# Hybrid encoder layer on eight cores: attention's DMAs issued by SP, the diagonal's mask by a narrower value product, the next rows' sums of squares on DVE

## The chip, the cores and the metric

The kernel runs on the 8 cores of one Trainium2 chip. Each core takes one batch entry and does the same program; nothing passes between cores. The metric is the device time of the slowest core in microseconds. Engines are called PE (TensorE), DVE (VectorE), ACT (ScalarE), POOL (GpSimd) and SP (SyncE, which here only issues DMAs).

## What is computed

One trunk layer over a prompt of 4096 tokens and a sample of 64 tokens with 2048 cached positions. The parts that matter here:

```python
h = rmsnorm(x, norm1_g) * (1 + sc1) + sh1
u, v, c_q, c_kv, k_r = split(h @ w_in)            # u, v through gelu
y_a = u * (masked w_s applied over chunks of 128 of v + b_s)
q = mla_queries(c_q, ...)                         # 8 heads of 64 + 32 rotary
k, vv = mla_keys_values(rmsnorm(c_kv), krope)
mask = (k_pos // 64) <= (q_pos // 64)             # block-causal, chunks of 64
y_b = softmax(where(mask, q @ k.T * SCALE, -inf)) @ vv
x = x + g1 * (concat(y_a, y_b) @ w_out)
h2 = rmsnorm(x, norm2_g) * (1 + sc2) + sh2
x = x + g2 * ((silu(gate) * up) @ w_ffn_out)      # gate, up = split(h2 @ w_ffn_in)
```

## The kernel before

The program first computes the conditioning vectors and writes all weights as bfloat16 into scratch memory (to about 430 us). Then it goes through nine blocks of rows (`BL`): block 0 is the sample (64 rows), blocks 1 to 8 are 512 prompt rows each, in four tiles of 128 (`NT`).

A block n has two parts. In the first PE does the projections of block n, with the first FFN matmuls of block n-1 between them (`fill`). The second is attention. It runs over `NU = 8 * G` units (head h, group gi). In a prompt block a group is one tile of 128 keys: 4(n-1) past tiles, held in KH and VH, which are loaded per head (keys) and per pair of heads (values), and four diagonal tiles, held in KB and VB. A unit is: scores on PE (`scores`, L1044), exponential on ACT (`expo`, L1354), value product on PE (L1072). PE issues the scores two units ahead (`NLOOK`); exponentials go to four buffers in turn. A ones block beside the values gives the sum of the exponentials in the other 64 rows of the result, and at the end of a head DVE does a reciprocal (L1643) and a product (L1645) from one of two PSUM banks. Block 0 has three groups per head of up to eight tiles with 64 columns each.

For the diagonal tile j only the columns from 128 j on are computed, and the 64 late keys must not count for the first 64 of these columns: POOL zeroes that corner of the exponentials (`memset`, L785) and PE waits for it (`g_mz`).

Between the units stands other work, from a list that `b_entries` writes by hand and `b_places` spreads over the units by a cost per entry: the FFN output matmuls of block n-1 (`o`, L896, 176 of them in four passes of four chunks, added to rows in XO by DVE's `out_add`, L1524), the loads of the next block's rows (`xl`), their sums of squares and norms (`xs`), their transposes (`t1`, L838, and DVE's modulation, L1498), the reload of this block's rows (`xr`) and of x1 rows (`xo`). Each engine walks the list in its own program and takes from it what is its own.

ACT issues the attention's DMAs: ahead of the first exponential the block's keys and values to scratch (`store_kv`, L1186 and L1188: one store and four), then the next head's keys (`load_keys`, L1173) in unit 3 of a head and each second head its values (`load_values`, L1180), and the `xl`, `xo` and `xr` loads and the stores of y (L1368, L1203, L1232, L1213). Ahead of its exponentials it also waits until the last latent stores have landed. A sum of squares (`sum_in`, L1139) is one ACT activation with accumulation; POOL's `root_in` takes the root (L683, L686), DVE's `scale_in` (L1488) multiplies.

SP issues the weight loads (L491) into a ring FR of four slots, in the order of `ring_plan`; a slot is loaded again when PE has passed it. In attention these are the chunks of `w_ffn_out` (`ring_o`). At the head of a block it loads the projection weights.

After attention PE does the output projection (L1089), which waits for the last head's division, then the next block's u.

## Time and profile before

| | |
|---|---|
| median of 3 runs | 2852.16 us (2847.59 to 2941.95) |
| the profiled execution | 2849.58 us, span 2848.0 us on the slowest core (core 6; cores 2816.1 to 2848.0) |
| busy: PE, DVE, ACT, POOL | 2147.4, 893.2, 1122.8, 481.6 us |
| mean granted clock of PE on that core | 0.868 |
| DMA | 525.43 MB, 184 GB/s on the mean |

Busy time is the time in which an engine has an instruction at work. Matmuls are pipelined, so one lasts longer than the distance to the next. An idle stretch is put down to the engine or the DMA whose event ended it; "issue" is time in which the profile shows nothing waited for. A name such as "ps<-CH,VH" is output and inputs, and "L1072" a line of the kernel. A matmul's form "128*64" is the rows and columns of its weights. The granted clock is the share of TensorE's full clock of 2.4 GHz; its other level is 1.2 GHz.

### The profile page before, as it was taken

What the parts mean: (1) busy time and instruction counts of PE and PEld (TensorE: products, weight loads), DVE (VectorE), ACT (ScalarE), POOL (GpSimd) and SP (SyncE); (2) the same over time, 40 slices, a digit from 0 to 9 for tenths busy, and PEclk for the clock granted to TensorE, in tenths of its full rate; (3) what the DMA queues carried; (4) which work ended last, traced back from release to release, by engine and by line L of the source; (5) the groups of instructions that cost most, each with busy time, mean ns of one, the idle gap of its engine ahead of it and who ended that gap; (6) DMA issues with size and microseconds to landing.
All of it is one profiled execution on the core that took longest, in us unless ns stands there. A gap on an engine that the chain in (4) does not pass through costs nothing.

```text
span 2848.0 us, 36906 instructions; the slowest of 8 cores (2816.1 to 2848.0 us)
## 1 busy us (share of the span) xinstructions
PE 2147.4 (75%) x10991; PEld 1002.9 (35%) x10991; DVE 893.2 (31%) x1181; ACT 1122.8 (39%) x2069; POOL 481.6 (17%) x1013
## 2 busy tenths in 40 slices
PE   6800004356499889889998988898889898999899
PEld 1200002234244335334443443353435344443344
DVE  0115202223534433343334323332333223332221
ACT  0110232322223423443374247435742586258720
POOL 0000003305115104102400320041004100230000
PEclk9855556567799889999999999998999999999999
DMA  7578995454743853674576366536653656355444
GB/s 212 181 235 267 294 276 168 143 169 140 250 143 133 251 196 113 212 236 150 161 222 216 106 198 202 198 114 203 197 203 112 188 189 204 124 169 171 146 133 155
DMA packets 210633, 525.43 MB, mean 184 GB/s; under 512 B 57797, under 2 KB 111621, under 8 KB 202886
## 3 DMA queue, kind: packets, MB, share of 16 engines
q1 hardware_dynamic: 124618, 365.55, 40.5%
q10 hardware_dynamic: 85824, 157.52, 17.7%
q8 instruction: 98, 1.61, 0.2%
q14 instruction: 93, 0.76, 0.1%
HBM read 434.85 MB, written 88.15 MB: 184 GB/s over the span
## 4 chain that ended last, share of the span: by engine, by line
PE 63%; DMA 11%; DVE 6%; POOL 6%; issue 5%; ACT 4%; ACTq 4%; SPq 2%; DVEq 0%; POOLq 0%
PE ps L881 18%; PE ps L896 11%; PE ps L1072 8%; PE ps L1044 8%; PE ps L1089 5%; POOL ST L686 4%; DMA AT<-w_ffn_in 3%; PE ps L811 3%; DVE CH L1643 2%; PE ps L920 2%; PE ps L1026 2%; ACTq L1188 2%; DMA AT<-w_ffn_out 2%; PE ps L865 1%; SPq L491 1%
## 5 line engine op out<-in xcount | busy, mean ns | idle before, releaser
L1354 ACT ACTIVATE CH<-ps 128x512 bf16<-128x512 f32 (+3 forms) x1176 | 628.6, 560 | 289.5 <-PE ps L1044 175.8
L881 PE MATMUL ps<-HF,FR 128*128 128x512 bf16 (+1 forms) x3168 | 660.6, 366 | 18.7 <-DVE UT L1541 8.1
L896 PE MATMUL ps<-FR,AT 128*128 128x512 bf16 (+1 forms) x1452 | 490.0, 396 | 23.0 <-DVE HA L1498 18.6
L881 PEld LDWEIGHTS ps<-HF,FR 128*128 128x128 bf16 x3168 | 292.3, 100 | 347.3 <-issue 41.7
L1072 PE MATMUL ps<-CH,VH 128*128 128x512 bf16 (+1 forms) x1024 | 360.7, 373 | 57.6 <-ACT CH L1354 57.1
L1044 PE MATMUL ps<-QT,KH 96*128 96x512 bf16 (+1 forms) x1024 | 360.2, 377 | 43.5 <-DMA KH<-s_k_s 36.8
L1643 DVE RECIPROCAL CH<-ps 64x512 f32<-64x512 f32 (+1 forms) x72 | 219.2, 3044 | 459.1 <-PE ps L1072 458.3
L1161 ACT ACTIVATE SG<-ps 128x512 f32<-128x512 f32 (+1 forms) x198 | 110.0, 556 | 447.2 <-PE ps L881 439.9
L686 POOL TENSOR_TENSOR ST<-ST,CF 128x1 f32<-128x1 f32 (+5 forms) x181 | 244.4, 1350 | 27.1 <-POOL ST L683 0.4
L1509 DVE TENSOR_TENSOR AT<-ps,SG 128x512 bf16<-128x512 f32 (+1 forms) x198 | 126.4, 638 | 383.4 <-PE ps L881 372.8
L838 PE MATMUL ps<-CB,VG 64*128 64x64 bf16 x8 | 0.9, 225 | 305.3 <-DVE VG L1488 304.4
L683 POOL TENSOR_SCALAR ST<-ST 128x1 f32<-128x1 f32 (+5 forms) x181 | 43.9, 242 | 1080.6 <-ACT VG L1139 435.1
L896 PEld LDWEIGHTS ps<-FR,AT 128*128 128x128 bf16 (+1 forms) x1452 | 145.0, 102 | 198.4 <-issue 58.9
L785 POOL MEMSET CH<- 64x64 bf16 x256 | 38.7, 153 | 858.6 <-ACT CH L1354 854.9
L1072 PEld LDWEIGHTS ps<-CH,VH 128*128 128x128 bf16 x1024 | 97.5, 104 | 193.9 <-issue 105.6
L1044 PEld LDWEIGHTS ps<-QT,KH 96*128 96x128 bf16 x1024 | 96.4, 103 | 146.3 <-issue 60.1
L1072 PE MATMUL ps<-CH,VB 128*128 128x256 bf16 (+4 forms) x264 | 81.7, 311 | 47.6 <-POOL CH L785 44.6
L1089 PE MATMUL ps<-WC,UT 128*128 128x512 bf16 (+1 forms) x264 | 76.9, 418 | 45.3 <-DVE YB L1645 45.3
L838 PEld LDWEIGHTS ps<-CB,VG 64*128 64x128 bf16 x8 | 0.5, 107 | 307.1 <-issue 307.1
L1524 DVE TENSOR_TENSOR XO<-ps,XO 128x512 f32<-128x512 f32 (+1 forms) x66 | 45.5, 690 | 200.8 <-PE ps L896 200.7
L1026 PE MATMUL ps<-WC,HA 128*128 128x288 bf16 (+3 forms) x528 | 85.8, 318 | 0.0
L1128 ACT ACTIVATE CH<-FR 128x2816 bf16<-128x2816 f32 x8 | 20.0, 2541 | 158.6 <-DMA FR<-w_ffn_in 158.6
(153 smaller groups left out, 2116.9 us busy)
## 6 DMA issues: line engine op xcount, KB each, us to landing
FR<-s_ffn_in SPq DMA_DIRECT2D x99, 1024.0 KB, 5.2
FR<-s_ffn_out SPq DMA_DIRECT2D x64, 768.0 KB, 4.8
FR<-s_ffn_out SPq DMA_DIRECT2D x64, 640.0 KB, 5.1
CH<-x_p ACTq DMA_DIRECT2D x48, 512.0 KB, 5.9
WC<-s_wout SPq DMA_DIRECT2D x9, 2048.0 KB, 9.3
FR<-w_ada SPq DMA_DIRECT2D x11, 1536.0 KB, 8.7
XO<-y_p ACTq DMA_DIRECT2D x64, 256.0 KB, 5.7
y_p<-XO ACTq DMA_DIRECT2D x64, 256.0 KB, 4.3
```

The costliest lines, as they stand in the source:

```text
L686: e.tensor_tensor(out=ST(0, rows, o, (1, w)), in0=ST(0, rows, o, (1, w)), in1=CF(0, rows, C_MH, (1, w)), op=ALU.pow).then_inc(sem, 1)
L811: ins = e.matmul(PS[cb](0, 2, 0, (1, 512)), lhsT=CF(0, 128, C_SC + kc * 2, (1, 2)), rhs=t_(0, 128, o_ + cb * 512, (1, 512)), start=(kc == ...
L881: ins = e.matmul(PS[b](0, 128, 0, (1, B.NQ)), lhsT=FR(0, 128, base + (j % 2) * 2048 + kc * 256 + part * 128, (1, 128)), rhs=HF(0, 128, kc ...
L896: ins = e.matmul(PS[b](0, B.rows, 0, (1, 512)), lhsT=AT(0, 128, j * TB + tts[i] * B.rows, (1, B.rows)), rhs=FR(0, 128, base + (j - OCH[c][ ...
L1026: ins = e.matmul(PS[b](0, rows, 0, (1, w)), lhsT=HA(0, 128, kc * TB + s * rows, (1, rows)), rhs=WC(0, 128, wo + kc * w, (1, w)), start=(kc ...
L1044: ins = e.matmul(PS[b](0, rk, s_ * NQ + c0, (1, NQ - c0)), lhsT=keys(B, h, kt, rk), rhs=QT(0, 96, h * TB + c0, (1, NQ - c0)), start=True, ...
L1072: ins = e.matmul(PS[b](0, 128, c0, (1, NQ - c0)), lhsT=values(B, h, kt, rk), rhs=CHb(0, rk, pb + s_ * NQ + c0, (1, NQ - c0)), start=(gi == ...
L1089: ins = e.matmul(PS[b](0, rows, 0, (1, 512)), lhsT=src(0, 128, (g % 4) * TB + t * rows, (1, rows)), rhs=WC(0, 128, g * 1024 + half * 512, ...
L1161: e.activation(out=SG(0, 128, (j % 2) * 512, (1, B.NQ)), in_=PS[b](0, 128, 0, (1, B.NQ)), func=AF.Silu).then_inc(FREE[b], 1)
L1354: e.activation(out=CHb(0, rk, B_PT + ((B.u0 + u) % 4) * 512 + c0, (1, ncol)), in_=PS[b](0, rk, c0, (1, ncol)), func=AF.Exp, scale=SCALE).t ...
L1509: e.tensor_tensor(out=AT(0, 128, j * TB, (1, B.NQ)), in0=PS[b](0, 128, 0, (1, B.NQ)), in1=SG(0, 128, (j % 2) * 512, (1, B.NQ)), op=ALU.mul ...
L1643: e.reciprocal(out=rc, in_=PS[b](64 - y0, 64, 0, (1, NQ))).then_inc(S["v_rec"], 1)
```

## The change

Four things change together:

1. The DMAs of the attention stage are issued by SP. A new list `b_transfers` gives SP its entries with the unit from which each is due, sorted by it: the chunks of the FFN weights, the keys' and values' stores and loads, and the row loads and stores. SP has a wait ahead of each. The keys of the next head are due from unit 1 of a head. The next block's u and v weights are loaded after the attention list, ahead of the `xr` loads of tiles 2 and 3. Stores of the key cache of block 0, of latents and of x1, and the loads and stores at the end, stay on ACT.
2. The memset and its semaphore are gone. A diagonal value product is two matmuls: columns from 64 on of the diagonal part with all 128 keys, and the first 64 columns with the first 64 keys.
3. `sum_in` is on DVE: a product into SG and a reduction. POOL's root takes the factor 1/1024.
4. `xs` (sum) and the new `xn` (norm) are separate entries with no cost, at other places of the list; `xl` of tiles 2 and 3 comes earlier.

```diff
+    sums = [[("xs", t, 0), ("xs", t + 1, 0)] if nx else [] for t in (0, 2)]
+    norm = [[("xn", t, 0), ("xn", t + 1, 0)] if nx else [] for t in (0, 2)]
+    late = [("xr", t, 0) for t in range(min(2, BL[n].NT))] + [("t1", i, 0) for i in range(4) if nx]
     out = [("xl", 0, 0), ("xl", 1, 0)] if nx else []
-    out += o[0] + last[0] if o else []
-    out += [("xs", 0, 0), ("xs", 1, 0)] if nx else []
-    out += o[1] if o else []
+    if not o:
+        return out + sums[0] + norm[0] + [("xl", 2, 0), ("xl", 3, 0)] + sums[1] + norm[1] + late
+    out += o[0] + sums[0] + last[0] + norm[0] + o[1][:6]
     out += [("xl", 2, 0), ("xl", 3, 0)] if nx else []
...
+    out += o[1][6:] + last[1]
+    if len(o) == 2:
+        return out + sums[1] + norm[1] + late
+    out += o[2][:18] + sums[1] + o[2][18:] + norm[1] + last[2] + late + o[3] + last[3]
     return out
...
-    cost = [{"o": 1, "t1": 3, "xs": 3}.get(e[0], 0) for e in E]
+    cost = [{"o": 1, "t1": 3}.get(e[0], 0) for e in E]
...
+def b_transfers(n):
+    B, at = BL[n], {}
+    for u in range(B.NU):
+        for kind, a, z in BE[n][u]:
+            at[kind, a] = u
+            if kind == "o":
+                at["o", a, z[0]] = u
+    out = [(1, "kv", 0)] if n and n + 1 < NBLK else []
+    for p in range(len(BL[n - 1].passes) if n else 0):
+        out += [(at["o", p - 1, c] + 1 if p else 0, "ring", (p, c)) for c in range(4)]
+        out += [(at["xo", p], "xo", p)]
+        out += [(at["o", p] + 3, "yo", p)] if p + 1 < len(BL[n - 1].passes) else []
+    for t in range(4 if n + 1 < NBLK else 0):
+        out.append((at["xl", t], "xl", t))
+    for t in range(min(2, B.NT)):
+        out.append((at["xr", t] + 4, "xr", t))
+    for h in range(8):
+        if B.past and h < 7 or n + 1 < NBLK and BL[n + 1].past and n + 1 > 1 and h == 7:
+            out.append((h * B.G + 1, "k", h + 1))
+            if h in (0, 2, 4, 7):
+                out.append((h * B.G + 2, "v", h // 2 + 1))
+    return sorted(out, key=lambda x: x[0])
...
# SP, after the load of w_out
+            for u, kind, a in b_transfers(n):
+                if kind == "ring":
+                    ring_o(n - 1, a[0], a[1])
+                    continue
+                sf, vf = after(("s", n, 0))
+                q.wait_ge(sf, vf)
...
+                elif kind == "xl":
+                    if a < 2:
+                        q.wait_ge(S["v_xn2"], B.c4)
+                        q.wait_ge(STX[a], x1_count(n - 1, a) if n else 0)
+                    else:
+                        q.wait_ge(S["v_xn1"], BL[n + 1].c4 + a - 1)
...
+                elif kind == "k":
...
+                    sf, vf = after(("s", n, (a - 1) * B.G))
+                    q.wait_ge(sf, vf)
+                    load_keys(e, q, n + a // 8, a % 8)
...
+            if n:
+                store_y(e, q, n - 1, len(BL[n - 1].passes) - 1)
+            if n + 1 < NBLK:
+                ring_u(n + 1)
+                ring_v(n + 1)
+            for k in range(2, NT):
+                load_xr(e, q, n, k)
...
# PE, the value product
                 if not B.s and gi >= G - 4:
-                    q.wait_ge(S["g_mz"], B.m0 + 4 * h + gi - (G - 4) + 1)
+                    kt, rk, c0 = grp[0]
+                    e.matmul(PS[b](0, 128, c0 + 64, (1, NQ - c0 - 64)), lhsT=values(B, h, kt, 128),
+                             rhs=CHb(0, 128, pb + c0 + 64, (1, NQ - c0 - 64)), start=(gi == 0), stop=False)
+                    grp = [(kt, 64, c0)]
                 for s_, (kt, rk, c0) in enumerate(grp):
-                    ins = e.matmul(PS[b](0, 128, c0, (1, NQ - c0)), lhsT=values(B, h, kt, rk),
-                                   rhs=CHb(0, rk, pb + s_ * NQ + c0, (1, NQ - c0)),
+                    w = NQ - c0 if B.s or gi < G - 4 else 64
+                    ins = e.matmul(PS[b](0, 128, c0, (1, w)), lhsT=values(B, h, kt, rk), rhs=CHb(0, rk, pb + s_ * NQ + c0, (1, w)),
...
# DVE
+        def sum_in(n, t):
...
+            q.wait_ge(LDX[k], XL["xe", n, t][1])
+            q.wait_ge(S["v_sq1"], 2 * (B.c4 + t))
+            e.tensor_tensor(out=sq, in0=x, in1=x, op=ALU.mult).then_inc(S["v_sq1"], 1)
+            q.wait_ge(S["v_sq1"], 2 * (B.c4 + t) + 1)
+            e.tensor_reduce(out=ST(0, B.rows, 160 + t, (1, 1)), in_=sq, axis=AX.X, op=ALU.add).then_inc(S["v_sq1"], 1)
```

## Rows read from the trace of the kernel before

**Rows 1.** The page, busy time, share and instructions of each engine.
```profile
PE 2147.4 (75%) x10991; PEld 1002.9 (35%) x10991; DVE 893.2 (31%) x1181; ACT 1122.8 (39%) x2069; POOL 481.6 (17%) x1013
```

**Rows 2.** Windows of stages 2 to 8: busy per engine, granted clock, DMA.
```profile
925.10:1023.10 98.00, 74.33 (x334) 33.73 (x334) 44.86 (x37) 37.51 (x73) 8.30 (x40) 0.85 0.76 228
...
2535.50:2703.60 168.10, 152.26 (x689) 66.15 (x687) 38.57 (x25) 139.35 (x257) 4.67 (x32) 0.97 0.55 163
sum 940.40, PE 793.53 PEld 349.16 DVE 310.85 ACT 636.27 POOL 53.54; mean PE 113.36 PEld 49.88 DVE 44.41 ACT 90.90 POOL 7.65
```

**Rows 3.** The window of stage 1, columns PE, PEld, DVE, ACT, POOL, as above.
```profile
719.50:785.30 65.80, 30.95 (x145) 10.50 (x143) 40.53 (x31) 18.67 (x42) 8.28 (x40) 0.76 0.73 236
```

**Rows 4.** PE's waits from 925.1 to 2703.6: us, times, longest.
```profile
PE ps L1072 <- ACT CH L1354: 55.6, 32, 5.2
PE ps L1089 <- DVE YB L1645: 30.3, 6, 5.1
PE ps L1072 <- POOL CH L785: 23.5, 21, 2.2
PE ps L896 <- DVE HA L1498: 18.6, 6, 4.1
...
PE ps L1044 <- DMA KH<-s_k_p: 5.8, 2, 3.7
```

**Rows 5.** Timeline at the start of stage 3: start, us, what, idle before.
```profile
1161.98 4.43 ACTq L1188 DMA_DIRECT2D s_v_p<-VB  x4
...
1168.81 0.59 PE L1072 MATMUL ps<-CH,VH 128*128 128x512 bf16 x1 [3.83 <-ACT CH L1354]
```

**Rows 6.** Timeline of stage 8: its start, its middle, and what follows it.
```profile
2536.69 0.38 PE L896 MATMUL ps<-FR,AT 128*128 128x512 bf16 x1 [0.47 <-DVE AT L1509]
...
2537.96 0.38 PE L1072 MATMUL ps<-CH,VH 128*128 128x512 bf16 x1 [0.89 <-ACT CH L1354]
...
2619.96 0.38 PE L1072 MATMUL ps<-CH,VH 128*128 128x512 bf16 x1 [2.93 <-ACT CH L1354]
...
2703.64 1.86 PE L1089 MATMUL ps<-WC,UT 128*128 128x512 bf16 x4 [4.46 <-DVE YB L1645]
```

**Rows 7.** PE's waits in stage 8: us, times, longest.
```profile
PE ps L1072 <- ACT CH L1354: 10.0, 5, 3.2
...
```

**Rows 8.** Timeline, PE's matmuls of several forms at full clock.
```profile
738.97 0.33 PE L1044 MATMUL ps<-QT,KB 96*128 96x384 bf16 x1
...
739.23 0.62 PE L896 MATMUL ps<-FR,AT 128*64 128x512 bf16 x2
...
739.78 0.23 PE L1072 MATMUL ps<-CH,VB 128*128 128x128 bf16 x1
...
1292.43 3.61 PE L865 MATMUL ps<-HA,FR 128*128 128x512 bf16 x16 [0.64 <-ACT UT L1147]
...
1495.96 0.61 PE L838 MATMUL ps<-CB,CH 128*128 128x128 bf16 x8 [1.08 <-DVE CH L1488]
```

**Rows 9.** DVE's groups with shapes kept apart: busy, mean ns, idle before.
```profile
L1524 DVE TENSOR_TENSOR XO<-ps,XO 128x512 f32<-128x512 f32 x64 | 44.1, 690 | 200.8 <-PE ps L896 200.7
...
L1588 DVE TENSOR_REDUCE ST<-CH 128x8 f32<-128x512 f32 x32 | 21.8, 680 | 1.3 <-ACT CH L1289 0.6
```

**Rows 10.** Timeline at the start of stage 1.
```profile
730.40 0.58 PE L1072 MATMUL ps<-CH,VB 128*128 128x512 bf16 x1 [9.24 <-POOL CH L785]
...
735.91 3.36 DVE L1643 RECIPROCAL CH<-ps 64x512 f32<-64x512 f32 x1 [15.80 <-PE ps L1072]
```

**Rows 11.** Timeline of stage 0, which runs at half clock.
```profile
578.32 0.23 PE L1072 MATMUL ps<-CH,VB 64*128 64x64 bf16 x1
578.48 0.26 PE L1044 MATMUL ps<-QT,KB 96*64 96x64 bf16 x1
```

**Rows 12.** The chain that ended last, pieces of stage 0: start, us, what.
```profile
559.25 9.35 DMA CH<-x_p
...
611.70 3.28 DMA KH<-s_k_s
```

More of the change, by code:

```diff
@@ new lines, in store_kv @@
+    def store_kv(e, q, dst, F, kt0, count):
+        q.wait_ge(S["st_k"], 16 * count)
+        q.wait_ge(S["st_vb"], 64 * count)
+        e.dma_start(out=s_k[dst].d(kt0 * 128, (F, 96), (96 * F, 8), (1, 512)), in_=KB(0, 96, 0, (512, 8), (1, 512))).then_inc(S["st_k"], 16)
+        for p in range(4):
+            e.dma_start(out=s_v[dst].d(p * F // 128 * 192 * 128 + kt0 * 192, (F // 128 * 192, 128), (192, 4), (1, 192)),
+                        in_=VB(0, 128, p * 192, (768, 4), (1, 192))).then_inc(S["st_vb"], 16)
@@ new lines, in out_rows, with load_x1 @@
+    def out_rows(m):
+        return y_s if BL[m].s else y_p
+    def load_x1(e, q, m, p):
+        B = BL[m]
+        half, tts, _ = B.passes[p]
+        for i, tt in enumerate(tts):
+            o = oc_index(m, p, i)
+            k = o % 4
+            q.wait_ge(STX[tt], x1_count(m, tt))
+            q.wait_ge(STY[k], y_count(o - 4) if o >= 4 else 0)
+            e.dma_start(out=XO(0, B.rows, k * 512, (1, 512)),
+                        in_=out_rows(m).d((B.t0 + tt * B.rows) * D + half * 512, (D, B.rows), (1, 512))).then_inc(LDO[k], 16)
@@ new lines, in store_y, with load_xr @@
+    def store_y(e, q, m, p):
+        B = BL[m]
+        half, tts, _ = B.passes[p]
+        for i, tt in enumerate(tts):
+            k = oc_index(m, p, i) % 4
+            sf, vf = after(("o", m, p, i))
+            q.wait_ge(sf, vf)
+            e.dma_start(out=out_rows(m).d((B.t0 + tt * B.rows) * D + half * 512, (D, B.rows), (1, 512)),
+                        in_=XO(0, B.rows, k * 512, (1, 512))).then_inc(STY[k], 16)
+    def load_xr(e, q, n, t):
+        B = BL[n]
+        x_, x0 = XC[t]
+        if t < 2 and n + 1 < NBLK:
+            q.wait_ge(S["v_xn1"], BL[n + 1].c4 + t + 3)
+        elif t < 2:
+            q.wait_ge(S["v_xn2"], B.c4)
+            q.wait_ge(STX[t], x1_count(n - 1, t))
+        else:
+            last = oc_index(n - 1, len(BL[n - 1].passes) - 1, len(BL[n - 1].passes[-1][1]) - 1)
+            for o in range(last - 3, last + 1):
+                if o >= 0:
+                    q.wait_ge(STY[o % 4], y_count(o))
+            q.wait_ge(STX[t], x1_count(n - 1, t))
+        src = x_s if B.s else x_p
+        e.dma_start(out=x_(0, B.rows, x0, (1, D)), in_=src.d((B.t0 + t * B.rows) * D, (D, B.rows), (1, D))).then_inc(LDX[t], 16)
@@ L679, in pool_program, with rsqrt @@
         n_eps = [0]
-        def rsqrt(rows, o, i, w, sem):
-            e.tensor_scalar(out=ST(0, rows, o, (1, w)), in0=ST(0, rows, i, (1, w)), scalar1=EPS, scalar2=None, op0=ALU.add).then_inc(S["g_eps"], 1)
+        def rsqrt(rows, o, i, w, sem, scale=1.0):
+            e.tensor_scalar(out=ST(0, rows, o, (1, w)), in0=ST(0, rows, i, (1, w)), scalar1=scale, scalar2=EPS, op0=ALU.mult, op1=ALU.add).then_inc(S["g_eps"], 1)
             n_eps[0] += 1
@@ L696, in root_in @@
         def root_in(n, t):
[L697 to L698 removed]
+            q.wait_ge(S["v_sq1"], 2 * (BL[n].c4 + t + 1))
+            rsqrt(BL[n].rows, 164 + t, 160 + t, 1, S["g_rs1"], 1.0 / D)
         root_in(0, 0)
[L701 removed]
         for B in BL:
@@ L1182, in store_kv @@
-        def store_kv(dst, F, kt0, count):
-            q.wait_ge(S["st_k"], 16 * count)
-            q.wait_ge(S["st_vb"], 64 * count)
-            e.dma_start(out=s_k[dst].d(kt0 * 128, (F, 96), (96 * F, 8), (1, 512)), in_=KB(0, 96, 0, (512, 8), (1, 512))).then_inc(S["st_k"], 16)
-            for p in range(4):
-                e.dma_start(out=s_v[dst].d(p * F // 128 * 192 * 128 + kt0 * 192, (F // 128 * 192, 128), (192, 4), (1, 192)),
-                            in_=VB(0, 128, p * 192, (768, 4), (1, 192))).then_inc(S["st_vb"], 16)
@@ L1234, in act_program @@
-        sum_in(0, 0)
         stage_u(0)
@@ L1336, in act_program @@
             G = B.G
-            if not B.s and n + 1 < NBLK:
-                sf, vf = after(("kT", n, NT - 1))
-                q.wait_ge(sf, vf)
-                sf, vf = after(("vv", n, NT - 1))
-                q.wait_ge(sf, vf)
-                store_kv(0, SEQ, B.past, 4 + n - 1)
-            for t in range(max(0, NT - 2), NT):
-                q.wait_ge(S["st_c%d" % (t % 2)], 16 * tile_count(n, t))
-                q.wait_ge(S["st_r%d" % (t % 2)], 16 * tile_count(n, t))
             def expo(u):
@@ L1415, in act_program @@
             ffn_gate(m, j)
-        load_x1(m, 0)
-        store_y(m, 0)
-        load_x1(m, 1)
-        store_y(m, 1)
+        for p in range(2):
+            load_x1(e, q, m, p)
+            store_y(e, q, m, p)
     def mid_evac(e, q, n, i):
```

187 lines of the change are left out of this document (59 added, 128 removed).

## The prediction

> **What bounds the kernel now.** I read the page's busy table first: TensorE (PE) is busy 75% of the span and ScalarE (ACT) 39% [rows 1]. A share over the span hides stages, so the next view is the windows. The span falls into a preparation up to 559 us that the change hardly touches, an attention stage for each of the nine blocks, and between them projections with feed-forward fills. I call the attention stages 0 to 8 after their block. Stages 2 to 8 last 940.4 us together, and PE's granted clock in them runs from 0.85 to 0.97 of full speed [rows 2]. Stage 1 lasts 65.8 us [rows 3], stage 0 about 61.
>
> How much of the 940.4 is matmul work? At full clock 16 matmuls of 512 columns take 3.61 us; less the 0.38 that the last one lasts, 0.215 from one to the next, and I count 0.216. Eight of 128 columns take 0.61, less 0.2: 0.058 each [rows 8]. In stage n a head has 4(n-1) full key tiles with two matmuls of 512 columns each, and a diagonal of 512+384+256+128 columns for scores and again for values, 2560 in all or 1.08 us. Eight heads: 13.82(n-1) + 8.64 us. The previous block's FFN output adds 176 x 0.216 = 38.0 us, the next block's transposes 64 x 0.058 = 3.7 us (not in stage 8). For n = 2 to 8: 28 x 13.82 + 7 x 46.64 + 6 x 3.7 = 735.7 us. So 205 us of these stages are not matmul work at full clock; waits come first, and the slow clock behind them.
>
> The view of PE's waits names them: 55.6 us for ACT's exponentials, 30.3 for the last head's division (VectorE, DVE; stage 8's 4.5 ends outside that window [rows 6]), 23.5 for GpSimd's (POOL) zeroing of the mask, 18.6 for the next block's modulation, 5.8 for keys [rows 4]. The timeline shows why ACT is late. In stage 3 its four stores of values take 4.43 us to issue, and the first value product waits 3.83 us for the exponential behind them [rows 5]. Stage 8 stores no keys: the same place costs PE 0.47 + 0.89 us. Later in stage 8, where by the list ACT stores one pass's rows and loads the next's, PE waits 2.93 us. A stall costs again afterwards: four matmuls of 512 columns behind the 4.46 us take 1.86 us [rows 6], where 3 x 0.216 and the 0.38 of the last would be 1.03.
>
> **The change part by part.** *DMAs to SP.* ACT then only computes. At the start of stages 2 to 7 it needs the table load and one exponential, as in stage 8. I take stage 8's 1.36 us for each of seven stages: 9.5 us. The stores' issue does not vanish: SP pays it, with the keys of head 1 and the rows of the next block queued behind, none of them needed in the head that runs. ACT's squares leave too, with the exponentials' delays around them. *The queue itself:* SP's entries are in the order in which PE reaches them, but each waits in turn, so a row load that waits for a store holds up keys. Before, keys were issued in unit 3 of a head, now from unit 1, so stage 2's 5.8 us of key waits should fall to 2. Bounds: 0, or late keys in the short stages (a rival).
>
> *Squares on DVE.* Four tiles a block, a product and a reduction of 1024 elements each. The trace has neither; 512 columns take 0.69 and 0.68 us [rows 9], so at most 2.7 us a tile, and 1.4 if the wider ones took no longer. I take 2.6, since the nearest rows are the same operations on float32. That is 10.4 us a stage on top of 44.9 of 98 us [rows 2]: hidden under PE in stages 2 to 8, since with two value banks a division may be a head late. Without that cover it would be up to 10.4 us a stage. It is not hidden in stage 1, where a head is four units and a division alone takes 3.36 us. There DVE has 40.5 us of work [rows 3], then 50.9. Before, the first division started at 735.91, after a value product that began at 730.40 and 9.24 us late [rows 10]. With the product 8.6 us earlier and the slow clock after it 1 us shorter, the first division starts at 726.3, and 50.9 us of DVE work with 2 us of bubbles end at about 779.3, not 785.3: 6 us gained, far less than the waits alone suggest. Bounds: no bubbles (8), or squares at 2.7 and bubbles of 5 (3).
>
> *Stage 0.* Row entries have no cost now, so all fall in unit 0, where PE's first transposes wait for four tiles. Two loads after one another, each up to 9.35 us [rows 12] and less if the weights are not on the queue with them, with squares and norms behind each, put these transposes at 587 us. Then seven key loads of 3.28 us [rows 12] land one per head; with an exponential, a group of scores and the issue between them, 1.9 us, a head takes 5.2. The stage ends near 622 instead of 620: 2 us lost, bounds 4 gained and 10 lost. At the program's start the first squares are on the path, one pass on ACT before and two on DVE now: 1 us lost, between 0 and 2.6.
>
> *The narrower value product.* A diagonal product becomes two, the second with 64 rows of keys and 64 columns. The columns add up to the same; but 0.058 us is the least from one matmul to the next that these rows show, so a pair has at least 0.03 us more than its columns (and I leave it at that). The array's shape changes as well. A matmul 128 x 64 follows one of 128 x 128 with 384 columns (0.162 us) after 0.26: 0.10 more. After two of 512 columns, back to 128 x 128, the next starts 0.55 later, for 0.432: 0.12 more [rows 8]. I take these: 0.10 + 0.12 + 0.03 = 0.25 us a pair, and the 7 x 32 = 224 pairs of stages 2 to 8 cost 56 us, on PE's own path. Bounds: 0.03 a pair, 7 us, if this shape is free; and block 0's last product, which is 64 x 128 with 64 columns at half clock, 0.05 us, and is followed after 0.16 [rows 11]: 0.11 more on the way back, so 0.28 with the same on the way in and more at half clock, 63 us. The 32 pairs of stage 1 lie under DVE.
>
> The Trainium skill, page TensorEngine Tiling (Array Packing), section Tiling Modes, says that changing the tiling mode drains TensorE, and the rows above agree, with 0.10 and 0.12 us. By that rule the sum is as it stands; if only the shape's columns counted, it would come out 49 us lower.
>
> With the memset its 23.5 us go; they are not in the new sum.
>
> **The sum.** Stages 2 to 8: 735.7 matmul work, 9.5 starts, 34.8 last divisions (30.3 + 4.5, untouched), 18.6 modulation (untouched), 7 of half clock after it in four stages (1.7 us each, my reading of the clock there), 10.5 for idles too short for the list, 2 keys, 56 pairs: 874.1. The 10.5 comes from stage 8: 168.1 less 143.4 of matmul work, less waits of 0.5, 10.0 [rows 7] and 4.5, leaves 9.7; of it 3% of 152.3 us, 4.6, is its clock of 0.97 [rows 2]. Part of the other 5.1 is the gap before each masked product, so I take 1.5 a stage, between 0 and 5.1. Gain 940.4 - 874.1 = 66.3. With stage 1, stage 0 and the start: 66.3 + 6 - 2 - 1 = 69.3. The profiled execution took 2849.6 us (span 2848.0): 2849.6 - 69.3 = 2780.3. The median of the runs lies 2.6 us above the profiled one, so **2783 us**.
>
> **The rivals.**
> *The shape change costs little*: 49 us less, 2734. For it: no row shows 64 x 128 at full clock between wide products. Against it: both shapes in the rows cost 0.10 or more.
> *The drain is dearer,* 0.5 us a pair, the weight load exposed on both sides: 56 us more, 2839. For it: the second product is too short to hide a load. Against: the rows include their loads.
> *Keys come late in the short stages.* SP waits for a row store, and in stages 2 and 3 the keys of 14 heads come 3 us late, up to 3.7 before [rows 4]: 42 us, 2825. Against it: only two waits for these keys in all, and they are issued earlier now.
> *Slower than before:* FFN weights come late. Each stage loads 16 chunks behind SP's other entries; if each keeps PE waiting 1.2 us, 7 x 16 x 1.2 = 134 us, 2917. It decides from 69/112 = 0.6 us a chunk. Against: a slot is refilled three chunks ahead, 33 of 188 cost units, some 15 us even in stage 2, and PE waited for no such load before.
>
> On this last pair the Trainium skill, page DMA: Bandwidth & Descriptors, section Issuing engines are not separate DMA queues, says that DMAs of all issuing engines run on the same DMA engines and that spreading them saves only issue time. By it one queue loses no rate, and transfers could be late only through SP's own waits, which no row here shows.
>
> **How the numbers follow.** My forecast 0.52 (its own range 2765 to 2808), shape change free 0.17, keys late 0.16, drain dearer 0.09, weights late 0.06. The time is the likeliest case's. The range 2725 to 2822 takes in the free shape change and the bounds of stages 0 and 1, and leaves out the dearer drain, the late weights and half of the late keys. About 2% is what a measurement tells from no change: faster by more is below 2795, slower above 2909. Faster: 0.8 of my forecast and all of the free shape change, 0.6; slower 0.04; the rest 0.36.
>
> **What the profile would show.** Right: the first value product of stages 2 to 7 waits about 1 us; no wait for POOL's mask; stage 3 near 100 us, stage 8 near 159; the 64-row product follows and is followed 0.1 us late; stage 1 ends with DVE full. Wrong: waits for keys or FFN weights in the list of PE's waits, 0.06 us from start to start around the narrow product, or a stage 0 well over 64 us.

## The result, and the profile after

The changed kernel takes 2824.07 us in the median of 17 runs (2806.27 to 3105.6), the kernel before 2849.6 us beside it (2840.48 to 3125.11). The ratio is 0.9895, 95% interval 0.9874 to 0.9915: 1.05% faster, about 30 us, where 2783 us and 69 us were forecast; the median lies 2 us above the forecast's range. In some executions one die runs at a lower clock whatever the kernel; those runs are left out of all ratios here.

The profiled execution took 2838.5 us, on core 7. Its page's row of busy times, as in [rows 1]:

```profile
PE 2224.6 (78%) x11247; PEld 1025.3 (36%) x11247; DVE 971.0 (34%) x1247; ACT 1103.0 (39%) x2003; POOL 447.7 (16%) x757
```

The view of cores, span and mean granted clock:

```profile
core 3: 2781.0 us, clock 0.869
core 4: 2797.2 us, clock 0.864
...
core 6: 2821.9 us, clock 0.857
core 7: 2837.0 us, clock 0.854
```

Cores 6 and 7 are longer for a reason of their own. PE's window of 96 us in stage 7 on core 4 (us, PE busy, granted clock, DMA share, GB/s):

```profile
2254.00:2350.00 96.00, 94.97 (x479) 1.00 0.54 171
```

And the windows of core 7, the same stretch and 10 us in it:

```profile
2254.00:2350.00 96.00, 96.00 (x418) 0.83 0.51 160
```
```profile
2280.00:2290.00 10.00, 10.00 (x43) 0.81 0.44 132
```

Core 7 is fully busy at 0.83 of full clock. Its stages 2 to 8 sum to 904 us, those of cores 0 to 5 to 885 on the mean. So I read the change on core 3, in both kernels. Its span in this execution is a short one: over the eleven executions of the changed kernel that the ratio counts, core 3 took 2781.0 to 2809.1 us, 2799 on the mean, and the means of the eight cores lie between 2798 and 2803. Windows of stages 1, 2, 3 and 8 on core 3, columns as in [rows 2, 3], the kernel before:

```profile
707.30:767.20 59.90, 32.66 (x144) 11.46 (x142) 40.48 (x31) 18.67 (x42) 7.73 (x40) 0.76 0.72 240
907.90:1005.30 97.40, 72.33 (x338) 32.23 (x337) 45.26 (x37) 37.53 (x73) 8.30 (x40) 0.89 0.76 243
1144.40:1250.40 106.00, 83.27 (x402) 37.44 (x401) 45.34 (x37) 56.30 (x105) 8.23 (x40) 0.94 0.76 236
...
2513.10:2674.80 161.70, 148.91 (x689) 65.36 (x688) 38.57 (x25) 139.29 (x257) 4.67 (x32) 0.99 0.54 171
```

And after:

```profile
706.10:776.60 70.50, 53.00 (x177) 17.22 (x175) 49.99 (x39) 15.24 (x34) 5.39 (x8) 0.50 0.56 180
917.20:1014.60 97.40, 76.97 (x370) 33.41 (x369) 54.42 (x45) 34.13 (x65) 5.03 (x8) 0.88 0.71 215
1153.70:1256.50 102.80, 85.69 (x434) 37.88 (x433) 54.48 (x45) 53.15 (x97) 5.03 (x8) 0.95 0.74 219
...
2477.70:2635.60 157.90, 151.82 (x722) 66.65 (x721) 38.57 (x25) 140.01 (x257) 0.00 (x0) 0.99 0.49 152
```

Stage 8 came as forecast (near 159). Stage 2 gained nothing, stage 3 only 3 us, and stage 1 is 10.6 us longer at a granted clock of 0.50 instead of 0.76. Over all stages of core 3: stage 0 lasts 61.5 us instead of 57.8, stage 1 70.5 instead of 59.9, stages 2 to 8 880 instead of 929.

In stage 1 each of DVE and PE waits for the other. Core 3 again, early and late in the stage:

```profile
721.76 3.35 DVE L1664 RECIPROCAL CH<-ps 64x512 f32<-64x512 f32 x1 [2.87 <-PE ps L1206]
...
754.61 1.21 DVE L1497 TENSOR_TENSOR SG<-CH 128x1024 f32<-128x1024 f32 x1
...
762.31 1.01 PE L968 MATMUL ps<-CB,CH 128*128 128x128 bf16 x8 [10.41 <-DVE CH L1506]
```

Early on, PE takes 7.0 us for a head at half clock, and DVE, which needs 4 us for a division, idles 2.9 us before the next one. Late in the stage PE stands still for 10.4 us until DVE has done the squares of two tiles (from 754.61, 5.2 us) and their norms.

PE's waits on core 3 through stages 2 to 8, as in [rows 4], in the kernel before:

```profile
PE ps L1072 <- ACT CH L1354: 49.7, 28, 4.8
PE ps L1089 <- DVE YB L1645: 34.7, 7, 5.1
PE ps L1072 <- POOL CH L785: 24.7, 21, 3.1
PE ps L896 <- DVE HA L1498: 18.8, 6, 4.2
...
PE ps L1044 <- DMA KH<-s_k_p: 6.1, 2, 4.9
```

And in the changed kernel:

```profile
PE ps L1222 <- DVE YB L1666: 34.3, 7, 5.0
PE ps L1174 <- DMA KH<-s_k_p: 31.2, 8, 9.1
...
PE ps L1206 <- ACT CH L1401: 5.2, 7, 0.9
...
PE ps L1026 <- DVE HA L1516: 3.4, 4, 2.0
```

The waits for the exponentials and for the mask are gone, as forecast. The waits for keys went from 6 to 31 us, and the waits for the next block's modulation, which the forecast left alone, fell by 15. The timeline of stage 3, which begins at 1153.7, shows where the keys are late:

```profile
1158.28 0.34 SPq L533 DMA_DIRECT2D s_k_p<-KB  x1
1158.67 6.47 SPq L535 DMA_DIRECT2D s_v_p<-VB  x4
...
1165.18 0.88 SPq L520 DMA_DIRECT2D KH<-s_k_p  x1
...
1171.40 0.59 PE L1174 MATMUL ps<-QT,KH 96*128 96x512 bf16 x1 [6.99 <-DMA KH<-s_k_p]
```

SP starts on the rows and stores only when the stage's first exponential is done (its next entry goes out at 1156.38), and it issues the four value stores in 6.47 us. The keys of head 1 stand behind them: they are issued 11.5 us into the stage and land 6 us later. PE computes scores two units ahead, so it needs these keys before head 0 has ended: it stops 10.7 us into the stage, for 7 us. In the kernel before, on the same core, stage 3 begins at 1144.4, and ACT, which had begun on its stores at 1143.49, issued the same keys 7.8 us into it:

```profile
1152.24 0.33 ACTq L1173 DMA_DIRECT2D KH<-s_k_p  x1
```

So the keys, due from unit 1 instead of unit 3, leave 3.7 us later than before. In stage 8, which stores nothing, no key is waited for.

PE's matmuls around two diagonal pairs of stage 8, at full clock:

```profile
2609.95 0.35 PE L1201 MATMUL ps<-CH,VB 128*128 128x448 bf16 x1
2610.24 0.20 PE L1206 MATMUL ps<-CH,VB 64*128 64x64 bf16 x1
2610.37 0.23 PE L1174 MATMUL ps<-QT,KB 96*128 96x128 bf16 x1
...
2610.66 0.30 PE L1201 MATMUL ps<-CH,VB 128*128 128x320 bf16 x1
2610.89 0.20 PE L1206 MATMUL ps<-CH,VB 64*128 64x64 bf16 x1
2611.02 0.39 PE L1174 MATMUL ps<-QT,KH 96*128 96x512 bf16 x1
```

At 0.216 us per 512 columns the wide part has 0.189 and 0.135 us of columns; the next starts after 0.29 and 0.23, 0.10 more. The narrow one has 0.027 and takes 0.13, again 0.10 more. A pair costs 0.20 us, forecast 0.25.

### The profile page after: what moved, and what is told of

Read it like the earlier page. It is cut to its first block, busy times and chain, and to the rows that moved or that the text cites. A ratio compares the mean times of both kernels' runs of the same rounds, so it can differ in the third digit from the quotient of the medians.

```text
span 2837.0 us, 36823 instructions; the slowest of 8 cores (2781.0 to 2837.0 us)
## 1 busy us (share of the span) xinstructions
PE 2224.6 (78%) x11247; PEld 1025.3 (36%) x11247; DVE 971.0 (34%) x1247; ACT 1103.0 (39%) x2003; POOL 447.7 (16%) x757
## 3 DMA queue, kind: packets, MB, share of 16 engines
q1 hardware_dynamic: 182154, 489.43, 54.4%
## 4 chain that ended last, share of the span: by engine, by line
PE 68%; DMA 11%; DVE 6%; SPq 4%; issue 4%; POOL 3%; ACT 3%; ACTq 1%; DVEq 0%; POOLq 0%
PE ps L1011 21%; PE ps L1026 10%; PE ps L1174 9%; PE ps L1206 7%; PE ps L1222 5%; DMA AT<-w_ffn_in 3%; PE ps L941 3%; PE ps L1156 3%; POOL ST L825 2%; PE ps L1050 2%; DMA KH<-s_k_p 2%; DVE CH L1664 2%; DMA AT<-w_ffn_out 2%; PE ps L995 2%; SPq L535 1%
## 5 line engine op out<-in xcount | busy, mean ns | idle before, releaser
L1401 ACT ACTIVATE CH<-ps 128x512 bf16<-128x512 f32 (+3 forms) x1176 | 640.1, 559 | 329.4 <-PE ps L1174 298.0
L1011 PE MATMUL ps<-HF,FR 128*128 128x512 bf16 (+1 forms) x3168 | 675.9, 371 | 17.8 <-DVE UT L1560 8.1
L1026 PE MATMUL ps<-FR,AT 128*128 128x512 bf16 (+1 forms) x1452 | 500.0, 399 | 10.6 <-DVE AT L1527 4.2
L822 POOL TENSOR_SCALAR ST<-ST 128x1 f32<-128x1 f32 (+5 forms) x181 | 53.0, 293 | 1947.5 <-DVE ST L1499 979.9
L1174 PE MATMUL ps<-QT,KB 96*128 96x256 bf16 (+4 forms) x264 | 84.9, 323 | 0.0
L1222 PE MATMUL ps<-WC,YB 128*128 128x512 bf16 (+1 forms) x264 | 77.3, 421 | 0.0
```

Source lines behind the costliest of these rows:

```text
L1011: ins = e.matmul(PS[b](0, 128, 0, (1, B.NQ)), lhsT=FR(0, 128, base + (j % 2) * 2048 + kc * 256 + part * 128, (1, 128)), rhs=HF(0, 128, kc ...
L1026: ins = e.matmul(PS[b](0, B.rows, 0, (1, 512)), lhsT=AT(0, 128, j * TB + tts[i] * B.rows, (1, B.rows)), rhs=FR(0, 128, base + (j - OCH[c][ ...
L1174: ins = e.matmul(PS[b](0, rk, s_ * NQ + c0, (1, NQ - c0)), lhsT=keys(B, h, kt, rk), rhs=QT(0, 96, h * TB + c0, (1, NQ - c0)), start=True, ...
L1222: ins = e.matmul(PS[b](0, rows, 0, (1, 512)), lhsT=src(0, 128, (g % 4) * TB + t * rows, (1, rows)), rhs=WC(0, 128, g * 1024 + half * 512, ...
L1401: e.activation(out=CHb(0, rk, B_PT + ((B.u0 + u) % 4) * 512 + c0, (1, ncol)), in_=PS[b](0, rk, c0, (1, ncol)), func=AF.Exp, scale=SCALE).t ...
```

## The experiments

In the table stages run from the first score matmul to the first matmul of the output projection, as means over the eight cores of each profile (cores 0 to 5 for the changed kernel). "Keys" are PE's waits for KH in stages 2 to 8 on core 3; they differ by core, in the changed kernel from 31 to 37 us. For the kernel before, cores 0 to 5 alone give 929 us in stages 2 to 8.

| kernel | ratio to before (95%) | stage 0 | stage 1 | 2 to 8 | keys |
|---|---|---|---|---|---|
| before | 1 | 59.3 | 61.5 | 931 | 6.1 |
| changed, parts 1 to 4 | 0.9895 (0.9874 to 0.9915) | 62.8 | 70.3 | 885 | 31.2 |
| part 1 alone | 0.9815 (0.9785 to 0.9845) | 49.0 | 53.2 | 899 | 36.7 |
| part 2 alone | 1.0143 (1.0052 to 1.0235) | 58.0 | 69.7 | 952 | 5.7 |
| without part 2 | 0.9837 (0.9789 to 0.9885) | 63.3 | 65.9 | 874 | 40.7 |
| without part 3 | 0.9911 (0.9859 to 0.9963) | 57.6 | 64.8 | 897 | 39.1 |
| without part 4 | 1.0072 (1.0046 to 1.0099) | 51.2 | 73.1 | 952 | 36.4 |
| key and value stores later (S) | 0.9801 (0.9746 to 0.9856) | 63.2 | 70.0 | 860 | 16.3 |
| S, memset, root later | 0.9702 (0.9671 to 0.9732) | 63.6 | 63.2 | 837 | 17.8 |
| S, mask by ACT's bias | 0.9694 (0.9666 to 0.9722) | 63.3 | 62.9 | 835 | 30.1 |
| S, pairs of 128 rows (no mask) | 0.9761 (0.9616 to 0.9906) | 63.5 | 62.2 | 830 | 25.3 |
| S, one product (no mask) | 0.9683 (0.9653 to 0.9714) | 62.6 | 62.1 | 832 | 26.7 |
| S, bias, early squares on ACT | 0.9611 (0.9591 to 0.963) | 57.2 | 52.1 | 834 | 19.2 |
| the same, keys two units earlier | 0.9743 (0.9709 to 0.9777) | 51.1 | 51.7 | 874 | 6.9 |
| the same, head 1's keys behind the weights | 0.9483 (0.9435 to 0.9532) | 50.8 | 52.0 | 806 | 3.6 |

**The stores moved behind the second head's keys (S).**

```diff
-    out = [(1, "kv", 0)] if n and n + 1 < NBLK else []
+    out = [(B.G + 2, "kv", 0)] if n and n + 1 < NBLK else []
```

> The changed kernel with one entry of SP's list moved: the stores of this block's keys and values (one and four DMAs) are due behind the second head's keys instead of ahead of the first. Theory A (SP's stores sit in front of the first keys: they take SP 6.5 to 6.8 us to issue, and TensorE waits 31 to 36 us for keys in stages 2 to 8, longest 7.9 to 9.1): the long wait of each short stage shrinks by about 6 us, all key waits fall from 34 to about 12 us, with the half clock behind them the kernel gains 20 to 28 us on the changed kernel: about 2800 us, 0.981 of before. Rival B (the keys are late because the transfer itself takes long beside the weights): issue order matters little, waits stay above 25 us, time within 5 us of the changed kernel's 2824. Rival C: the store moved behind makes later keys or the next block's first keys late by as much as it gains.

Stage 3 on core 3, SP and then PE's waits in stages 2 to 8:

```profile
1165.82 0.48 SPq L520 DMA_DIRECT2D KH<-s_k_p  x1
...
1176.17 0.38 SPq L520 DMA_DIRECT2D KH<-s_k_p  x1
1176.71 0.33 SPq L533 DMA_DIRECT2D s_k_p<-KB  x1
1177.09 7.32 SPq L535 DMA_DIRECT2D s_v_p<-VB  x4
```
```profile
PE ps L1174 <- DMA KH<-s_k_p: 16.3, 7, 4.2
```

The stage begins at 1161.4, so the first keys are issued 4.4 us in. The waits fell by 15 us on core 3, stages 2 to 8 by 25 on the mean, the ratio from 0.9895 to 0.9801, some 27 us: theory A, though the waits fell by less than its 22. About half of the waits stayed.

**Part 2 undone.** POOL's memset and the single product as before; everything else as in the changed kernel.

```diff
+                if not B.s and gi >= G - 4:
...
+                    e.memset(CHb(64, 64, B_PT + ((B.u0 + u) % 4) * 512 + (gi - (G - 4)) * 128, (1, 64)), 0.0).then_inc(S["g_mz"], 1)
                 for kind, a, z in b_fill(n, u):
                     if kind == "xs":
+                        q.wait_ge(S["g_mz"], n_mz)
                         root_in(n + 1, a)
```

> The changed kernel with part 2 undone: POOL zeroes the corner of the exponentials again and a diagonal value product is one matmul of all 128 keys. Theory A (the pair costs 0.20 us more than one product: 0.10 to 0.12 ahead of the 64-row matmul, 0.10 with it): 224 pairs give back 45 us in stages 2 to 8, the waits for the mask come back at 25 us or less, and stage 1, which ran at a granted clock of 0.50 all through with pairs and at 0.76 without, gets its clock back: 70 us becomes about 60. Together 25 to 30 us less than the changed kernel: about 2797 us. Rival B (pairs and mask are even, because short gaps ahead of each masked product and half clock after the waits come back as well): 2815 to 2830. Rival C for stage 1 (its 10 us come from the squares or the list's order, not from the pairs): stage 1 stays at 70.

Stage 8 is 4.3 us shorter (153.6 us), stage 1 4.4 and back at a clock of 0.73, stages 2 to 8 11. The gain is smaller than 25 to 30 us since stage 2 lost 11.7 on core 3 (109.1 us). Its timeline shows POOL's root between two masks:

```profile
957.96 1.22 POOL L823 TENSOR_SCALAR ST<-ST 128x1 f32<-128x1 f32 x1 [20.00 <-DVE ST L1506]
...
961.63 0.33 POOL L925 MEMSET CH<- 64x64 bf16 x3
...
961.92 0.59 PE L1212 MATMUL ps<-CH,VB 128*128 128x512 bf16 x1 [5.32 <-POOL CH L925]
```

POOL had taken the root's place in the list and waited for DVE's squares; three masks were queued behind it. A mask on POOL and squares on DVE don't go together in that order. Stage 1 has such waits too, 9.9 us, so its 4.4 us understate what the pairs cost there.

**Part 2 alone**, on the kernel before: the memset and its wait are gone, and the value product is the pair of the change.

```diff
-                    q.wait_ge(S["g_mz"], B.m0 + 4 * h + gi - (G - 4) + 1)
...
+                    grp = [(kt, 64, c0)]
```

> The kernel before with part 2 alone: no memset, each diagonal value product in two matmuls. Theory A: stages 2 to 8 lose 45 us by 224 pairs at 0.20 us and gain the 23.5 to 25 us of mask waits and a few short gaps, stage 1 loses 10 us by its clock: 20 to 30 us slower than before, 2875 us, ratio 1.007 to 1.011. Rival B (the pairs only pay off through gaps: mask and pairs even): ratio 0.998 to 1.003. Rival C (stage 1's loss is due to the squares or the list): stage 1 of this kernel stays at 60 to 66 us.

```profile
709.30:779.10 69.80, 50.60 (x176) 16.59 (x173) 40.57 (x31) 18.90 (x42) 4.20 (x8) 0.55 0.65 207
```

Stage 1 on core 3, with the old list and ACT's squares: 69.8 us at 0.55. So the pairs alone cost this stage 8 us, without squares on DVE or the new list; that leaves open what those cost on top. The ratio, 1.0143, is above what I expected (1.007 to 1.011), though its interval reaches 1.0052; on the stages the loss is 21 and 8 us, less 1 in stage 0.

**Part 3 undone.** The activation of before, in ACT's walk of the list:

```diff
                 expo(u)
+                for kind, a, z in b_fill(n, u):
+                    if kind == "xs":
+                        sum_in(n + 1, a)
```

> The changed kernel with part 3 undone: each sum of squares is one ACT activation again, at the places of the new list; ACT still issues none of the attention's DMAs. Theory A: the squares on DVE cost nothing in stages 2 to 8; in stage 1 they stand with 4.9 us right ahead of the norms that TensorE waits 10.4 us for, so stage 1 becomes 3 to 5 us shorter, stage 0 2 to 4 shorter, and the program's start 1 us; in stages 2 to 8 an exponential waits behind a 1.1 us square four times a stage, 0 to 3 us a stage: between 5 us faster and 12 slower than the changed kernel. Rival B (DVE's extra 10 us a stage is what makes stage 1 10 us longer and late divisions): 15 us faster or more.

Stages 0 and 1 are 5.2 and 5.5 us shorter, stages 2 to 8 12.6 longer, with 15.4 us of waits for exponentials on core 3 instead of 5.2, and 39.1 for keys instead of 31.2. The whole is even, at the edge of what theory A allowed. Squares on DVE pay in long stages and cost in short ones.

**The root later, with the memset.** S, part 2 undone, and on POOL:

```diff
-                    if kind == "xs":
+                    if kind == "xn":
                         root_in(n + 1, a)
```

> The changed kernel with the stores of keys and values behind the second head's keys and with part 2 undone (POOL's memset, one product), and with POOL's root taken at the list's place of the norm instead of the sum. In the run with the memset back stage 2 lasted 108 to 111 us, 10 more than with pairs, with two POOL waits, 5.9 us the longest: there POOL stood before the root, waiting for DVE's squares, with the next mask queued behind it. Theory A (it is that queue order): POOL's waits in stage 2 fall below 2 us in all, stage 2 is at 90 to 97 us, and stages 2 to 8 sum to about 825 to 835, against 858 to 865 of the moved stores with pairs: 2740 to 2755 us. Rival B (the masks are late by themselves, or DVE's squares keep the divisions late): stage 2 stays above 103 and the whole above 2765.

Stage 2 is at 94.0 us on core 3 (109.1 with the root early), and its two longest waits for POOL, 11.2 us together, are gone: theory A for the order. The sum, 837, is just above the 825 to 835 expected.

**A mask without pair or memset.**

```diff
+                if not B.s and u % G >= G - 4:
...
+                    ins = e.activation(out=CHb(0, 128, B_PT + ((B.u0 + u) % 4) * 512 + c0, (1, 64)), in_=PS[b](0, 128, c0, (1, 64)), func=AF.Exp,
+                                       scale=SCALE, bias=ST(0, 128, 240, (1, 1)))
+                    c0, ncol = c0 + 64, ncol - 64
```

> The changed kernel with the stores of keys and values behind the second head's keys, and the mask made in a third way: for a diagonal tile ACT does the first 64 columns in an activation of their own, with a bias per partition of -10000 for the late 64 keys and 0 for the others, so these exponentials are zero; one value product of 128 rows, no memset, no pair. Theory A: TensorE does no more than with an unmasked product; 224 pairs at 0.20 us go, 45 us, and stage 1's clock comes back (5 to 10 us); ACT has 32 more activations a stage, at most 0.28 us each as the 128-column exponential, 9 us a stage where it is busy at most 83% of stage 8. 2725 to 2740 us. Rival B (ACT becomes late): the exponentials of the diagonal units, two units ahead, come late by 0.2 us each, and TensorE waits 0.1 to 0.25 us per diagonal unit: 22 to 55 us of the gain go, 2750 to 2785 us.

ACT is not late: its waits stay at 5.2 us, stage 8 lasts 153.0 (151.7 without any mask, below). But the kernel was expected at 2725 to 2740 and has 2761.44 in the median: stages 2 to 8 gained 25 us, not 45. The waits for keys rose, from 16.3 to 30.1 us on core 3 and by 9 on the mean of the cores. That shorter heads reach their keys sooner would explain it, and neither theory had it. If every stage pays the 1.3 us of stage 8, the activations cost another 9.

**The pair's price taken apart**, on S: pairs of 128 rows, and in a second kernel one product without a mask.

```diff
-                    grp = [(kt, 64, c0)]
+                    grp = [(kt, 128, c0)]
```

> The pair's cost taken apart: stores of keys and values behind the second head's keys, and of each diagonal pair the second matmul takes all 128 rows of keys too, so that the shape of the array never changes (the late 64 keys then count for the first 64 columns: the mask is left out). Theory A (the change of shape costs it): from the wide matmul to the narrow one 0.19 us instead of 0.29 (448 columns), from the narrow one to the next 0.03 to 0.06 instead of 0.13; 0.14 to 0.20 us a pair less, stage 8 from 157.9 to 152 to 153.5, stages 2 to 8 together 31 to 45 us less than with the 64-row matmul, and stage 1 clocks up again. Rival B (a second instruction of 64 columns costs it whatever its rows): stage 8 stays at 157 to 158 and the whole within 8 us of the moved stores with 64-row pairs, 2779.

> The bound of any mask: stores of keys and values behind the second head's keys, one value product of 128 rows per diagonal tile and no mask at all (the late 64 keys count: the mask is left out). Theory A (0.20 us a pair): stage 8 at 151.5, stages 2 to 8 together 45 us less than with pairs, about 815; stage 1 60 to 65 by its clock; the kernel at 2725. Rival B (the price forecast, 0.25 a pair): 56 us less and 2715. Rival C (something else takes the place of the pairs, such as DVE's divisions or keys): less than 30 us gained.

PE in stage 8 with 128-row pairs, and then stage 1's window:

```profile
2471.86 0.35 PE L1201 MATMUL ps<-CH,VB 128*128 128x448 bf16 x1
2472.05 0.19 PE L1206 MATMUL ps<-CH,VB 128*128 128x64 bf16 x1
2472.08 0.22 PE L1174 MATMUL ps<-QT,KB 96*128 96x128 bf16 x1
```
```profile
728.20:789.70 61.50, 31.38 (x180) 12.98 (x177) 49.98 (x39) 15.10 (x34) 5.39 (x8) 0.77 0.64 194
```

The same two instructions, with 128 rows: 0.19 and 0.03 us, their columns and nothing more. Stage 8 is 151.7 us with them and 151.7 with one product. The whole price of the pair is the 64-row shape: (157.9 - 151.7) / 32 = 0.19 us, at theory A's upper end. With it stage 1 is at 69 us and 0.57, without it at 61.5 and 0.77. The Trainium skill, page TensorEngine Tiling (Array Packing), section Tiling Modes, says that changing the mode drains TensorE; the trace agrees, with 0.10 us on either side. Over stages 2 to 8 only 28 to 30 us came back, not 43 to 45 (rival C of the unmasked run, which was expected at 2725 us and by its ratio takes some 2758): the waits for keys rose by 9 to 10 us on core 3, and no run separates the last 5.

**Squares of blocks 0 to 2 on ACT**, the others on DVE, on S with the bias mask (SQA is 2).

```diff
+                for kind, a, z in b_fill(n, u):
+                    if kind == "xs" and n + 1 <= SQA:
+                        sum_in(n + 1, a)
```

> The version with moved stores and ACT's bias mask, and the squares of blocks 0 to 2 (program start, stages 0 and 1) on ACT again, those of blocks 3 to 8 on DVE. With all squares on ACT stage 1 had been 5.7 us shorter and stage 0 4 to 6, and stages 2 to 8 12 us longer. Theory A (DVE's squares stand right ahead of the norms in the short stages, and only there): stage 0 at 57 to 60, stage 1 at 57 to 59, stages 2 to 8 as they were, 828 to 842: about 10 us less than the bias mask alone, 2751. Rival B (in stage 1, now at a granted clock of 0.7, ACT's squares hold up the exponentials instead): less than 4 us gained.

Stage 1 went from 62.9 to 52.1 us, more than theory A had said, stage 0 from 63.3 to 57.2, the long stages stayed: 2732.8 us. PE's wait for the norms in stage 1 fell from 11.8 to 5.8 us on core 3. So once the pairs are gone, squares on DVE cost this stage 10.8 us, more than the pairs did.

**Keys earlier.** SP now waits for the last scores of the head before, not for the next head's first exponential; stores are spread over heads 2 to 6.

```diff
-            out.append((h * B.G + 1, "k", h + 1))
+            out.append((h * B.G - 1, "k", h + 1))
```

> The same as e9 with the next head's keys due two units earlier (SP waits only until the last scores of the head before have been computed, as their buffer is free then) and the five stores of keys and values spread over heads 2 to 6. TensorE waited 19 us for keys in stages 2 to 8 with the bias mask, the longest 5.4 us at heads 1 and 3 of stage 2. Theory A (SP's queue ahead of the keys is what makes them late): key waits fall from 19 to below 10 us, the stages after them run at a higher clock, 8 to 15 us less than e9. Rival B (the landing beside the weights' transfers takes the time, DMA share is 0.7 in stage 2): waits stay within 4 us of what they were.

PE's waits on core 3:

```profile
PE ps L1038 <- DMA FR<-s_ffn_out: 55.9, 8, 8.9
...
PE ps L1186 <- DMA KH<-s_k_p: 6.9, 2, 3.6
```

SP's timeline at the start of stage 8, which begins at 2457.1:

```profile
2459.59 0.33 SPq L521 DMA_DIRECT2D KH<-s_k_p  x1
2460.01 2.17 SPq L591 DMA_DIRECT2D FR<-s_ffn_out  x4
```

The key waits went and 56 us of waits for FFN weights came. With h = 0 the new due unit is -1, so head 1's entry is first in SP's list, and it waits for the stage's first exponential; four loads of weights that could have gone out before the stage are behind it. That is the rival I had given 0.06, by one misplaced entry: 40 us on stages 2 to 8. Neither theory had it.

**Head 1's keys behind those four loads**, the rest as in the last.

```diff
-            out.append((h * B.G - 1, "k", h + 1))
+            out.append((h * B.G - 1 if h else 0, "k", h + 1))
...
-    return sorted(out, key=lambda x: x[0])
+    return sorted(out, key=lambda x: (x[0], 0 if x[1] == "ring" else 1 if x[1] == "k" else 2) if x[0] == 0 else (x[0], 0))
```

> The same as e10, but the first keys of each stage (head 1's) stand behind the four loads of FFN weights that are due at once, and ahead of the row loads. In e10 these keys, which wait for the stage's first exponential, stood ahead of the weights, and TensorE waited for the weights once in each stage, 7.4 to 8.8 us, 49.8 together. Theory A (each wait is a place in SP's queue): the waits for FFN weights go, and those for keys fall from e9's 19 to 27 us to below 10 us; with less half clock stages 2 to 8 sum to 815 to 828 instead of 826 to 838, and the kernel takes 2715 to 2728 us. Rival B (the transfers are late by themselves): the weights' waits go but key waits come back at 15 us or more, and the kernel is at e9's 2733 within 5 us.

Stages 2 and 3 on core 3:

```profile
916.20:1000.90 84.70, 67.33 (x337) 31.13 (x336) 54.27 (x45) 38.78 (x97) 5.03 (x8) 0.95 0.80 247
1141.00:1232.70 91.70, 79.44 (x402) 36.88 (x401) 54.40 (x45) 57.42 (x129) 5.03 (x8) 0.97 0.80 240
```

Neither keys nor weights are waited for any more (3.6 us in all for keys on core 3, none for weights among the larger waits). The transfers were never too slow: in stage 2 DMA share is higher here, 0.80, than where keys were late, 0.71, with the same bytes (247 GB/s for 84.7 us, 215 for 97.4). Stages 2 to 8 take 806 us, below the 815 to 828 expected, and the kernel, which leaves nothing of the layer out, has a ratio of 0.9483 (0.9435 to 0.9532). It beats both kernels. Earlier keys and spread stores came together, so their shares aren't separated.

**Part 1 alone**, with the list, squares and memset of before, and **part 4 undone**. Both have:

```diff
-    cost = [{"o": 1, "t1": 3}.get(e[0], 0) for e in E]
+    cost = [{"o": 1, "t1": 3, "xs": 3}.get(e[0], 0) for e in E]
```

> The kernel before with part 1 alone: the attention's DMAs on SP in the order of the changed kernel, with the list, the squares on ACT and POOL's memset of before. Theory A: TensorE's 50 us of waits for the exponentials fall to about 10 to 15 us (the squares stay on ACT), the waits for keys come at about 35 us, the mask's stay at 25; with less half clock behind the waits stages 2 to 8 are 20 to 40 us shorter than before's 929, stage 1 stays at 60: about 2820 us, ratio 0.985 to 0.992. Rival B (DMAs on SP are worth nothing until the keys come in time): ratio 0.997 or more.

> The changed kernel with part 4 undone: the list and the costs of before, each sum of squares directly followed by its norm. TensorE's waits for the next block's modulation fell from 18.6 to 3.3 us in the changed kernel, which the prediction had left untouched. Theory A (the separate norm far ahead of the transposes does it): these waits come back to 15 us or more and the kernel is 10 to 25 us slower than the changed one, 2835 to 2850 us. Rival B (it is ACT and DVE being free of other work at the transposes): waits stay below 8 us and the kernel within 8 us of 2824. In stage 1 the pairs keep the clock at 0.50 either way: 66 to 74 us.

Part 1 alone is faster than the four parts together, and better than the 0.985 to 0.992 expected. It gains 10 us in stage 0, 8 in stage 1 and 33 in the others, with the late keys in it. Parts 2 to 4 then lose 14 and 17 us in stages 0 and 1 and gain 14 in the others. Without the new list the changed kernel is slower than before, by more than theory A had said; PE waits for the norms of the next rows:

```profile
PE ps L967 <- DVE CH L1505: 41.5, 6, 7.9
```

The waits for modulation are 10.6 us there, below the 15 of theory A, and 16.8 to 18.8 in the three kernels with ACT's squares and the old list, 5.5 with ACT's squares and the new one. So it is the list that took them away, and squares on DVE need it.

## Why the prediction was wrong

The waits that the four parts would remove were read rightly, and so was most of the sum of stages 2 to 8. On core 3 it is 735.7 us of matmul work, 45 for 224 pairs and 82.7 of waits (34.3 division, 31.2 keys, 5.2 exponentials, 3.4 modulation, 5.3 and 3.3 for DVE's sums into XO and AT); that leaves 16 of 880 for slow clock and short idles, where 17.5 was forecast. By its steps:

- **"The queue itself" failed.** It priced keys at 2 us; they took 31.2 on core 3. Its premise, keys issued earlier than before because they are due in unit 1 instead of unit 3, was not so: in stage 3 they left at 11.5 us instead of 7.8. An entry's unit says when it may go, not when SP gets to it: SP first waited for an exponential and then had rows and 6.5 us of store issue ahead of them. Nor was it so that the keys of head 1 are not "needed in the head that runs": with scores two units ahead, PE stopped for them within head 0. Moving the stores gave 25 us. The rival "keys come late in the short stages" named the place, but had 0.16, and gave another cause (a wait for a row store) and 42 us.
- **"The 32 pairs of stage 1 lie under DVE" failed.** DVE's 50.9 us of work were right (49.99), but it idled some 12 us among them instead of 2, and began 8.7 us into the stage instead of 6.8. PE, at a clock of 0.50, took longer for a head than DVE for a division: the 64-row shape costs this stage 8 us (part 2 alone, and again 64 against 128 rows). Then PE waited 10.4 us for norms behind DVE's squares, which cost 5.5 us beside the pairs and 10.8 without them. So 6 us gained were forecast, and 9 lost on the mean of the cores. Why the clock stays low, no run shows.
- **"Modulation, untouched" missed** a gain of 15 us from the list's order.
- **The pair** was mis-sized: 0.20 instead of 0.25, 11 us in the kernel's favour. (The bound of 0.28 does not come out of its terms: 0.11 + 0.11 + 0.03 is 0.25.)
- **Stage 0** was forecast 2 us longer and is 3.5; but part 1 alone makes it 10 shorter, so the other parts cost 14 there. Undone singly, the list gives back 11.6 us and the squares 5.2.
- **What it was subtracted from.** The 940.4 us are core 6, the slowest; the eight cores average 931, core 3 took 929. The new sum of 874.1 has little in it that is core 6's own, so some 10 us of its lateness were counted as gain.
- **Right:** the start of stages 2 to 7 (5.2 us of waits in seven stages, 9.5 forecast), no mask wait, stage 8 (157.9 against 159), the divisions untouched, time lost on both sides of the narrow product, squares hidden in the long stages (54.4 of 97.4 us in stage 2).

That stages 2 to 8 came within 6 us of the forecast 874.1 on core 3 is in part luck: keys cost 29 us more, and modulation, pairs and starts, none of them foreseen so, gave 31 back.

Core 3 gained 41 us in the two profiled executions where 69 were forecast, and the ratio says 30. The eleven executions of the changed kernel settle the difference: the mean of all their cores is 2800 us, and that of 22 executions of the kernel before, from the later runs, 2831.5. An average core gained 31 us, and core 3's 2781.0 is the shortest of its eleven. The clock of 0.81 to 0.83 on cores 6 and 7 made the profiled execution the slowest of the eleven; it does not carry the difference, as these two cores average 2798 and 2802 like the others.

## What to carry to other kernels

DMAs moved to an idle issuing engine are free only as far as their order there is right: write down for each entry what it waits for, how long its issue takes, and who needs what stands behind it. A store goes behind the next load that somebody waits for, and an entry that waits for an event goes behind those that could leave before it. When a change is made of parts, time them singly: here one part alone beat all four; the squares on DVE and the new list paid in the long stages and cost time in the first ones, and the pairs cost time alone and beside the others.
